# Forty-four first products moved one stage ahead, with a rebuilt gate table and column-tiled conditioning, in a hybrid decoder step

## The diff under test

- The first products and GELUs of the first 44 of the 128 dense tiles (11 groups) run in `peer_start`, 11 matmuls after each step of four tokens. Their results go to a scratch in memory, and `peer_prompt` loads them for its first 11 groups, which have only the second product.
- The one-hot rows are made by one instruction per token on VectorE, with the gate folded in; GpSimd's multiplication is gone, and the loops there are unrolled.
- The gate table is laid out so that each partition writes 32 KB rows; before, rows of 256 bytes. Four tiles' gates are read by one DMA. The last store of it may run on into the next stage.
- The accumulators are cleared by ScalarE.
- The conditioning product puts four column ranges of 512 in four quadrants of 32 output rows, and reads its weights in rows of 8 KB; before, 2 KB.

```diff
...
     CH = 512
-    KH = KD // 2
...
+    QUADS = 4
+    ROWS = P // QUADS
+    W = QUADS * CH
+    KP = 2
...
-            sp.dma_start(self.w[b][:, :, :], self.w_ada[:, e * self.KH:(e + 1) * self.KH, cols]).then_inc(self.w_loaded[b], 16)
+            sp.dma_start(self.w[b][:, :, :], self.w_ada[:, e * self.KP:(e + 1) * self.KP, cols]).then_inc(self.w_loaded[b], 16)
...
-            out = self.ps[c % 2][0:NC9, :]
-            ins = self.nc.tensor.matmul(out, self.cT[:, k, :], self.w[b][:, i, :], start=(k == 0), stop=False)
...
+            for q in range(self.QUADS):
+                r0 = q * self.ROWS
+                ins = self.nc.tensor.matmul(self.ps[g % 2][r0:r0 + self.ROWS, :], self.cT[:, k, :],
+                                            self.w[b][:, i, q * self.CH:(q + 1) * self.CH], start=(k == 0), stop=False)
+            if i == self.KP - 1:
                 ins.then_inc(self.w_used, 1)
...
-    PIECE = P // 2
-    PIECES = DT // PIECE
+PIECE = P // 2
+PIECES = DT // PIECE
+FOUR = 4
+EARLY = 11
...
+    ROUNDS = PIECES * TURNS
+    STEPS = ROUNDS * GROUPS
+    NU = 2
+    UP = EARLY * FOUR
+    KS = UP * KD // STEPS
...
+                if tile >= NU:
+                    sp.wait_ge(dotted, tile - NU + 1)
+                sp.dma_start(u[tile % NU][:, :, :], u_tiles[tile]).then_inc(u_loaded[tile % NU], 16)
...
-            def gate(piece, i, rounds, b4):
-                t, tokens = four(piece, i, b4)
-                pool.wait_ge(hits_ready, rounds * GROUPS + (b4 + 1))
-                pool.sem_inc(turn, 1)
...
+            for n in range(HK):
+                r = n % RING
+                if n >= RING:
+                    pool.wait_ge(used[r], n // RING)
+                pool.indirect_dma_start(ring[r][:, :], None, a["peer_u"], bass.IndirectOffsetOnAxis(
+                    ap=experts[:, 0, n:n + 1], axis=0)).then_inc(gathered[r], 16)
...
-            numbers = number_f[:, :].unsqueeze(1).to_broadcast([P, FOUR, P])
-            for piece in range(PIECES):
...
-                        V.tensor_tensor(hit[b4 % 2][:, :, :], numbers, by_choice[:, t, 0, tokens].unsqueeze(2).to_broadcast([P, FOUR, P]), ALU.is_equal)
-                        V.tensor_tensor(two[b4 % 2][:, :, :], numbers, by_choice[:, t, 1, tokens].unsqueeze(2).to_broadcast([P, FOUR, P]),
-                                        ALU.is_equal).then_inc(hits_ready, 1)
-                        for r in range(2 * b4, 2 * b4 + 2):
-                            dve.wait_ge(gathered[r], (rounds + 1) * 16)
...
-                            V.tensor_tensor_reduce(ring[r][:, :], ring[r][:, :], h[:, :], 1.0, 0.0, ALU.mult, ALU.add,
-                                                   dots_now[:, r:r + 1]).then_inc(used[r], 1)
...
+            for step in range(STEPS):
+                rounds, b4 = divmod(step, GROUPS)
+                t, first = divmod(step * FOUR, P)
+                if step >= 2:
+                    dve.wait_ge(multiplied, step - 1)
+                for n in range(FOUR):
+                    i1, i2, gate = (by_choice[:, t, j, first + n:first + n + 1] for j in range(3))
+                    V.tensor_scalar(one[step % 2][:, n, :], number_f[:, :], i1, gate, ALU.is_equal, ALU.mult)
+                    last = V.tensor_scalar(two[step % 2][:, n, :], number_f[:, :], i2, None, ALU.is_equal)
+                last.then_inc(hits_ready, 1)
+                for r in range(2 * b4, 2 * b4 + 2):
+                    dve.wait_ge(gathered[r], (rounds + 1) * 16)
+                    c = rounds * RING + r
+                    V.tensor_tensor_reduce(ring[r][:, :], ring[r][:, :], h[:, :], 1.0, 0.0, ALU.mult, ALU.add,
+                                           dots[:, c:c + 1]).then_inc(used[r], 1)
+            for r in range(RING):
+                dve.wait_ge(used[r], ROUNDS)
...
-                    for n in range(FOUR):
-                        last = nc.tensor.matmul(ps[b4][:, n * P:(n + 1) * P], two[b4 % 2][:, n, :], one[b4 % 2][:, n, :], start=True, stop=True)
-                    last.then_inc(multiplied, 1)
+            for step in range(STEPS):
+                b4 = step % GROUPS
+                pe.wait_ge(hits_ready, step + 1)
+                if step >= 4:
+                    pe.wait_ge(copied, step - 3)
+                for n in range(FOUR):
+                    last = nc.tensor.matmul(ps[b4][:, n * P:(n + 1) * P], two[step % 2][:, n, :], one[step % 2][:, n, :], start=True, stop=True)
+                last.then_inc(multiplied, 1)
+                for x in range(step * KS, (step + 1) * KS):
+                    tile, k = divmod(x, KD)
+                    if k == 0:
+                        pe.wait_ge(u_loaded[tile % NU], 16 * (tile // NU + 1))
+                        if tile >= 2:
+                            pe.wait_ge(hid_ready, tile - 1)
+                    ins = nc.tensor.matmul(ps_h[tile % 2][:, 0:DT], u[tile % NU][:, k, :], dense_hT[:, k, :], start=(k == 0), stop=(k == KD - 1))
+                    if k == KD - 1:
+                        ins.then_inc(dotted, 1)
...
+                nc.scalar.activation(hid[b][:, e, :], ps_h[tile % 2][:, 0:DT], ACT.Gelu_apprx_tanh).then_inc(hid_ready, 1)
+                if e == FOUR - 1:
+                    act.wait_ge(hid_ready, tile + 1)
+                    act.dma_start(hid_tab[tile // FOUR], hid[b][:, :, :]).then_inc(hid_stored[b], 16)
...
-                act.dma_start(gate_tab[:, :, piece * PIECE:(piece + 1) * PIECE], tab[:, :, :]).then_inc(stored[piece % 2], 16)
+                if at == 0 and piece >= 2:
+                    act.wait_ge(tab_stored[piece % 2], 16 * (piece // 2))
+                act.wait_ge(multiplied, step + 1)
+                nc.scalar.copy(tab[:, :, at:at + FOUR].rearrange("p i n -> p n i"),
+                               ps[step % GROUPS][:, :].rearrange("p (n i) -> p n i", n=FOUR)).then_inc(copied, 1)
+                if at + FOUR == PIECE:
+                    act.wait_ge(copied, step + 1)
+                    act.dma_start(gate_tab[piece], tab[:, :, :]).then_inc(tab_stored[piece % 2], 16)
+                while (tile + 1) * KD <= step * KS:
+                    leave(tile)
+                    tile += 1
...
+            act.wait_ge(tab_stored[0], 16 * ((PIECES + 1) // 2))
...
-                    sp.dma_start(g[e][:, :], gate_tab[:, bass.ds(group * FOUR + e, 1), :].rearrange("p o n -> p (o n)")).then_inc(g_loaded[e], 16)
-                    sp.wait_ge(dotted, group * FOUR + (e + 1))
-                    sp.sem_inc(turn, 1)
-                    sp.dma_start(u[e][:, :, :], u_tiles[bass.ds(group * FOUR + e, 1), :, :, :].rearrange("o p k e -> (o p) k e")).then_inc(u_loaded[e], 16)
+            for b in range(2):
+                sp.wait_ge(tab_stored[b], 16 * ((PIECES - b + 1) // 2))
+            def gates_of(group):
+                sp.wait_ge(w_ready, group * FOUR + FOUR)
+                sp.sem_inc(turn, 1)
+                sp.dma_start(g[:, :, :, :].rearrange("p c i n -> p c (i n)"),
+                             gate_tab[:, :, bass.ds(group * FOUR, FOUR), :].rearrange("c p i n -> p c (i n)")).then_inc(g_loaded, 16)
+            def values_of(group):
                 for q in range(NQ):
                     sp.wait_ge(summed, group * (NQ * DENSE) + (q + 1) * DENSE)
                     sp.sem_inc(turn, 1)
                     sp.dma_start(v[q][:, :, :], v_tab[:, bass.ds(group * FOUR, FOUR), q * 512:(q + 1) * 512]).then_inc(v_loaded[q], 16)
+            with sp.Fori(0, EARLY) as group:
+            with sp.Fori(0, EARLY) as group:
+                gates_of(group)
+                sp.dma_start(early[:, :, :], hid_tab[bass.ds(group, 1)].rearrange("o p e n -> (o p) e n")).then_inc(early_loaded, 16)
+                values_of(group)
+            with sp.Fori(0, GROUPS - EARLY) as full:
+                group = full + EARLY
+                for e in range(FOUR):
+                    sp.wait_ge(dotted, full * FOUR + (e + 1))
+                    sp.sem_inc(turn, 1)
+                    sp.dma_start(u[e][:, :, :], u_tiles[bass.ds(group * FOUR + e, 1), :, :, :].rearrange("o p k e -> (o p) k e")).then_inc(u_loaded[e], 16)
+                gates_of(group)
+                values_of(group)
...
+            def values(group):
                 pe.wait_ge(w_ready, group * FOUR + 2 * FOUR)
                 pe.sem_inc(turn, 1)
...
+            with pe.Fori(0, EARLY) as group:
+                values(group)
+            with pe.Fori(0, GROUPS - EARLY) as full:
+                for e in range(FOUR):
+                    pe.wait_ge(u_loaded[e], (full + 1) * 16)
+                    pe.sem_inc(turn, 1)
+                    pe.wait_ge(hid_ready, full * FOUR + (e + 1))
+                    pe.sem_inc(turn, 1)
+                    for k in range(KD):
+                        last = nc.tensor.matmul(ps_d[e % 2][:, 0:DT], u[e][:, k, :], hT[:, k, :], start=(k == 0), stop=(k == KD - 1))
+                    last.then_inc(dotted, 1)
+                values(full + EARLY)
...
```

(141 more changed lines are left out.)

148 lines of the change are left out of this document (49 added, 99 removed).

## The computation

```python
def adaln(c, w_ada, b_ada):                       # c: 1 + 8 rows, w_ada: 2048 x 12288
    m = jax.nn.silu(c) @ w_ada + b_ada
    return jnp.split(m, 6, axis=-1)
...
def peer_block(x, w_q, sub_keys1, sub_keys2, u_tab, v_tab):     # tables: 16384 x 2048
    ...
    e = (jnp.take_along_axis(i1, ci // PEER_TOPK, axis=-1) * N_KEYS
         + jnp.take_along_axis(i2, ci % PEER_TOPK, axis=-1))    # 8 heads x 16 experts per token
    g = jax.nn.softmax(sc, axis=-1)
    hid = jax.nn.gelu(jnp.einsum('td,thkd->thk', x, u_tab[e]).astype(jnp.float32))
    return jnp.einsum('thk,thkd->td', (g * hid).astype(x.dtype), v_tab[e])
```

## Baseline

| what | before |
|---|---|
| time, median of 3 (lowest to highest) | 5021.17 us (5015.75 to 5034.99) |
| the profiled execution's own time | 5010.52 us |
| its span | 5008.7 us |
| PE, DVE, ACT, POOL busy | 75%, 65%, 11%, 31% of the span |
| mean granted TensorE clock | 0.858 |
| moved by DMA | 1135.36 MB, 227 GB/s over the span |
| gate-table stage (one-hots, first gathers) | about 2573 to 3028 us |
| first and last start of a second product | 3092.8 and 4894.1 us |

### Its profile

One profiled execution on the slowest core, in us unless ns is written; L12 is line 12 of the kernel. 1 busy time (PEld: TensorE's weight loads), 2 busy tenths in 40 slices (PEclk: granted clock), 3 DMA queues, 4 the chain that ended last, 5 costly groups with the idle time before them and its releaser, 6 DMA issues. The chain is left out here.

```text
span 5008.7 us, 48755 instructions
## 1 busy us (share of the span) xinstructions
PE 3735.5 (75%) x14572; PEld 2395.2 (48%) x14572; DVE 3250.4 (65%) x4087; ACT 547.6 (11%) x977; POOL 1529.8 (31%) x1192
## 2 busy tenths in 40 slices
PE   8478999255488768949412225999999999999993
PEld 1247882132111256649402223666666666666660
DVE  0646999465899721249988985666656656566565
ACT  0242220122000012112101110000000000000000
POOL 0002430500366403213137772222223222222222
PEclk9687999567799879969755557999999999999996
DMA  7463346200322013242049898999989999899987
GB/s 270 151 202 102 113 148 227 89 11 7 114 84 85 20 58 121 84 160 68 17 154 336 324 340 318 396 379 383 371 340 376 382 376 377 342 376 378 381 327 281
DMA packets 404657, 1135.36 MB, mean 227 GB/s; under 512 B 110233, under 2 KB 183513, under 8 KB 315065
## 3 DMA queue, kind: packets, MB, share of 16 engines
q1 hardware_dynamic: 250986, 526.77, 29.6%
q0 software_dynamic: 81760, 572.78, 28.9%
q10 hardware_dynamic: 71808, 34.58, 2.6%
HBM read 1096.82 MB, written 41.41 MB: 227 GB/s over the span
## 5 line engine op out<-in xcount | busy, mean ns | idle before, releaser
L2511 PE MATMUL peer_ps_y<-peer_v,peer_w 128*128 128x512 f32 x2048 | 888.5, 594 | 60.3 <-DVE peer_w L2553 52.8
L2500 PE MATMUL peer_ps_d<-dense_hT,peer_u 128*128 128x256 f32 x4096 | 891.4, 380 | 31.2 <-DMA peer_u<-in_peer_u_tiles 31.2
L2500 PEld LDWEIGHTS peer_ps_d<-dense_hT,peer_u 128*128 128x128 f32 x4096 | 779.6, 190 | 151.0 <-issue 46.3
L2576 DVE SCALAR_TENSOR_TENSOR peer_acc<-peer_ring,peer_weight,peer_acc 128x2048 f32<-128x2048 f32 x256 | 601.4, 2349 | 93.8 <-DVE peer_acc L2560 63.3
L2511 PEld LDWEIGHTS peer_ps_y<-peer_v,peer_w 128*128 128x128 f32 x2048 | 387.0, 190 | 548.1 <-issue 548.1
L2480 POOL COPY peer_place<-experts 128x3 int32 (+2 forms) x129 | 27.7, 215 | 1193.8 <-DVEq L2578 1166.3
L2359 PE MATMUL dgate_ps<-dgate_one,dgate_two 128*128 128x128 f32 x512 | 124.8, 431 | 329.8 <-POOL dgate_one L2286 329.8
L2560 DVE TENSOR_TENSOR peer_acc<-peer_acc,peer_ps_y 128x512 f32<-128x512 f32 x256 | 176.3, 689 | 278.2 <-PE peer_ps_y L2511 212.7
L2484 POOL DMA_INDIRECT peer_ring<-in_peer_v,peer_place x256 | 316.9, 1238 | 123.3 <-POOL peer_place L2480 69.6
L257 PE MATMUL ada_ps_m<-ada_w,conditioning_T 128*9 128x512 f32 x768 | 342.3, 599 | 13.8 <-DMA ada_w<-in_w_ada 13.4
L473 PE MATMUL inp_ps<-inp_w,hT 128*128 128x458 f32 x1536 | 323.4, 372 | 23.1 <-POOL inp_w L454 17.2
(11 more groups left out here) (371 smaller groups left out, 4804.1 us busy)
## 6 DMA issues: line engine op xcount, KB each, us to landing
peer_u<-in_peer_u_tiles SPq DMA_DIRECT2D x128, 1024.0 KB, 11.4
peer_v<-in_peer_v SPq DMA_DIRECT2D x128, 1024.0 KB, 9.4
ada_w<-in_w_ada SPq DMA_DIRECT2D x48, 2048.0 KB, 7.8
ins_raw<-in_w_in SPq DMA_DIRECT2D x64, 458.0 KB, 4.4
inp_raw<-in_w_in SPq DMA_DIRECT2D x64, 458.0 KB, 3.5
outp_raw<-in_w_out SPq DMA_DIRECT2D x32, 512.0 KB, 4.0
route_raw<-in_peer_w_q SPq DMA_DIRECT2D x32, 512.0 KB, 3.8
scratch_gate_tab<-dgate_tab ACTq DMA_DIRECT2D x4, 4096.0 KB, 48.6
```

Source lines behind the costliest of these rows:

```text
L2500: last = nc.tensor.matmul(ps_d[e % 2][:, 0:DT], u[e][:, k, :], hT[:, k, :], start=(k == 0), stop=(k == KD - 1))
L2511: last = nc.tensor.matmul(ps_y[q % 2 * DENSE + t][:, :], w[:, e, t * P:(t + 1) * P], v[q][:, e, :], start=(e == 0), stop=(e == FOUR - 1))
L2576: own(V.scalar_tensor_tensor(out=acc[:, t, :], in0=ring[r][:, :], scalar=weight[:, bass.ds(i * SHARE + n, 1)], in1=acc[:, t, :], op0=ALU.m ...
```

## Expected

The prediction took TensorE to bound the dense groups, with DMA next, and transfers to bound the table stage and first 11 groups after the move: 5021 - 90 - 18 = 4913, stated as 4925 us for new waits; range 4860 to 5000.

## Measured

New time over old: 0.9697, so faster.

The changed kernel takes 4873.38 us in the median of four runs (4860.27 to 4874.24); before, 5019.92 us in the same comparison. That is 147 us less. The ratio of the means is 0.9697, with a 95% interval from 0.9671 to 0.9723. The profiled execution took 4860.27 us, 13 to 14 us less than the other three, and the profiled one of before (5010.52 us) was likewise shorter than the rest; so the two traces can be compared with each other.

What follows compares the result with a forecast made beforehand.

Steps and rivals of the forecast that it cites:

- The gain was counted in transfers: Table stage and first 11 groups: 1042 us of DMA work becomes 997; at share 0.96 this is 1039 us, 90 less.
- the forecast's stretch: The three stretches from 2573 to 3702 us, 1129 us long: gate-table stage, transition and first 11 groups.
- the share of 0.95 before: Dense groups: DMA engines at 0.95 right behind TensorE; with 306 us off TensorE, the first 11 groups run at DMA pace.
- Table stage +70 us, groups and their start -160 us: Gate-table stage expected to grow by some 70 us, the first 11 groups with the transition to shrink by 160.
- Small packets worth 75 us of transfer work: Gate table's stores: their queue costs 2.6% of the span, 130 us; removing most small packets was taken to save 75.
- First conditioning stage -18 us: First conditioning stage: TensorE-bound, 110 of 125 us; column tiling makes it wait for 33.5 MB, about 93 us; 18 counted.
- The other two conditioning parts give nothing: The other two conditioning uses lie beside VectorE chains as long or longer, so no gain was counted.
- VectorE would stay below the bound in the table stage: Table stage: VectorE, 407 us busy, was claimed to stay below the transfer bound.
- The way to a slower kernel: Table stage: clock stays at 0.53, moved products take 577 us, stage about 700, time near 5090; slower by over 0.5%: 0.10.
- 12 us were added for new waits between the engines: Whole kernel: the sum of 4913 us was raised to 4925 for new waits between the engines.

## Looking back

### Why the prediction was right in the whole and wrong in two reasons

The forecast was 4925 us, in a range of 4860 to 5000 us; measured were 4873 us, so the change brought 147 us, where 96 were expected (5021 to 4925).

**The main cause.** The largest piece that the runs isolate is a pair: 44 dense tiles' first products moved into the gate-table stage, together with a gate table stored in rows of 32 KB. With neither, the kernel takes 4937 us; with the long rows alone 4918; with the move alone 4935; with both 4873. The pair is worth 64 us, and the move without the long rows is worth 2. The move pays because TensorE in the table stage was busy for only 125 of 455 us, at a granted clock of 0.53, and could take in 332 us of products there. Against the same kernel without the move, the traces show the table stage 91 us longer (494 us instead of 402) and the dense groups with their start 140 us shorter.

**The other parts.** With neither of the pair the kernel is still 84 us faster than before (5021 to 4937 us). By the traces, 39 us of them are the first conditioning stage, which now ends at 97 us instead of 137.5; with the conditioning alone put back the median rose by 23 us, and its runs scatter too much to say more. Some 51 us are the table stage without moved products, 404 us instead of 455, in which the per-token one-hots, the loss of GpSimd's multiplication and the unrolled loops act together; they were not separated there. Against these, the first second product starts 76 us after that stage instead of 65. In the full change nothing is left of what the one-hots bring: with them and GpSimd's multiplication put back as before, everything else kept, the kernel took 4871 us, the same, since the stage then waits for transfers. The clearing of the accumulators on ScalarE and the reading of four tiles' gates by one DMA were not undone in any run.

**Point by point.**

- The gain was counted in transfers, over the table stage and the first 11 groups together: 997 us of DMA work at a share of 0.96, so 90 us less. The traces show 114 us from the start of the table stage to the first product of group 12 (1124 to 1010 us; the forecast's stretch ends at nearly the same place). The DMA work was nearly as forecast, 0.99 of 1010 us or 1000 us; the share was higher. So the size was near, 24 us too small, but only half of the reason was right, and that the number came near is in part luck. The table stage waits for transfers (DMA share 0.98; TensorE and VectorE wait 63 and 66 us for them). The first 11 groups do not: with the value rows of three tiles in four left out of ten groups, 31.5 MB less to load, the rate fell from 398 to 340 GB/s, and the time from their first second product to the first product of group 12 was 484 us instead of 485. VectorE's chain sets them: of 519 us it is busy 385 and waits 94 for its own results, by the trace alone, since no run shortens its work there. This is the step that failed: the share of 0.95 before was read as a second limit close behind TensorE, where the limit that came next was VectorE, at 362 of 610 us busy by a row that does not show its waits.
- Table stage +70 us, groups and their start -160 us: measured +39 and -153. The stage was over-priced by 31 us. The prediction shows no sum for its 70 us, so the term can't be named; what the traces show is that the stage moved 406 GB/s at a share of 0.98, where before it moved 324 at 0.89, and with the short rows put back it took 561 us at 358 GB/s.
- Small packets worth 75 us of transfer work: putting the 256-byte rows back added about 36 us of queue work, half of that, but cost 62 us of time. The cost came through ScalarE, which issues both the stores of the table and those of the moved tiles and computes the GELUs that TensorE waits for: three small stores behind table pieces held it for 45 to 50 us each. Without the move the same rows cost 18 us, at about 40 us of queue work (2.7% of the span instead of 1.9%). The Trainium skill ("DMA: Bandwidth & Descriptors", Specifications) puts the smallest transfer for full rate at 512 bytes; the runs agree in that the same bytes in rows of 256 took more queue work (2.9% of the span instead of 2.2%). That alone does not give the 62 us, since it would hold with and without the move alike.
- First conditioning stage -18 us: measured -40. The forecast's own figures, 125 us and 93 us of transfer, are 32 us apart, and it counted 18 without a reason. Two terms were mis-sized besides. The stage ended at 137.5 us and not with the 125 us slice that was read; and its 33.5 MB came at 383 GB/s over the stage, not at 360. That it would wait for transfers was right: TensorE's 256 matmul instructions take 44.0 us of busy time instead of 113.8, and it waits 42.1 us for weights. The Trainium skill ("TensorEngine Tiling (Array Packing)", When to Use Tiling) gives a stationary side of 32 columns fourfold column tiling. The trace comes near it in its best stretches: with the weights there, 16 instructions take 1.92 us in some bursts (2.9 to 3.6 us in others), where 32 took 13.90 us before, so 1.9 to 3.6 times less (the trace's ends of matmuls are modelled); over the whole stage, at a clock of 0.87 instead of 1.00, it is 2.6 times.
- The other two conditioning parts give nothing: both traces have the scan at 389 us and the selection unchanged. The run with the old conditioning at all three places, 23 us slower by the median, does not speak against it.
- VectorE would stay below the bound in the table stage: right in the full change. Without the moved products it is the bound, busy 401 of 405 us.
- The way to a slower kernel was a clock that stays at 0.53: it rose to 0.92 as TensorE's busy share rose from 28% to 79%, as was expected.
- 12 us were added for new waits between the engines. Behind the first 11 groups they are not seen: from the first product of group 12 to the last group's second products it takes 1170 us before and 1173 after.

```profile
L265 PE MATMUL ada_ps_m<-ada_w,conditioning_T 128*32 128x512 f32 x256 | 44.0, 823 | 42.1 <-DMA ada_w<-in_w_ada 42.1
...
L257 PE MATMUL ada_ps_m<-ada_w,conditioning_T 128*9 128x512 f32 x256 | 113.8, 603 | 8.3 <-DMA ada_w<-in_w_ada 8.3
```

These are the first conditioning stage's matmuls, after (the first line) and before: the busy time, and the idle time ahead of them with what ended it. And one burst of them from either timeline (start, duration), again after and before:

```profile
27.53 1.92 PE L265 MATMUL ada_ps_m<-ada_w,conditioning_T 128*32 128x512 f32 x16 [1.46 <-DMA ada_w<-in_w_ada]
...
34.55 13.90 PE L257 MATMUL ada_ps_m<-ada_w,conditioning_T 128*9 128x512 f32 x32
```

### What to carry to other kernels

Work of the engine that bounds a late stage can be moved to an earlier one where that engine idles; what it costs is set by what binds the earlier stage, here transfers. A part that shortens one engine's work can be worth nothing once another bound lies above it: with the move in place, the new one-hots made no difference (4871 and 4873 us). Before moving work, look at every queue that its results pass through: a store with short rows that cost 18 us by itself cost 62 us once small urgent stores stood behind it. A DMA share near 1 is no proof of a bound: a stage at 0.99 took as long as one at 0.93 (404 and 402 us), and one at 1.01 lost nothing when a seventh of its bytes was left out. Ask what the engines wait for, and add an engine's waits for its own results to its busy time.

### What was not expected of the hardware

- Issuing a store of 512 KB took 50.17 us on ScalarE's queue, 25 us behind a 4 MB store in rows of 256 bytes, and two others there took 48.85 and 45.42 us; behind the same 4 MB in rows of 32 KB, issues take 0.34 to 0.37 us.
- The share of the DMA engines was 1.01 at 398 GB/s and 0.89 at 340 GB/s in groups whose length did not change (485 and 484 us).
- With GpSimd's multiplications beside them, VectorE's dot products took 2477 ns in the mean instead of 2284; one that started inside such a multiplication took 3.12 us instead of 2.29.
